# The pooled gates of a hybrid attention block: Silu on ScalarE in place of tanh and a second multiply on VectorE

**Profiler page.** One profiled execution on the slowest core, in us unless ns is written; L12 is line 12 of the kernel. 1 busy time (PEld: TensorE's weight loads), 2 busy tenths in 40 slices (PEclk: granted clock), 3 DMA queues, 4 the chain that ended last, 5 costly groups with the idle time before them and its releaser, 6 DMA issues.

```text
span 333.2 us, 5047 instructions; the slowest of 8 cores (329.6 to 333.2 us)
## 1 busy us (share of the span) xinstructions
PE 319.3 (96%) x1881; PEld 280.7 (84%) x1881; DVE 249.4 (75%) x381; ACT 185.0 (56%) x337; POOL 69.7 (21%) x73
## 2 busy tenths in 40 slices
PE   8889999999999999999999999999989999999990
PEld 6678888888889899999999988788868888888890
DVE  2578988889995797977988989999776874744112
ACT  4588966293854655554826384756546573534112
POOL 0000657400000060622393622000000030301100
PEclk9999999999999999999999999999999999999996
DMA  5899898464765330576457634647699999500044
GB/s 150 280 320 334 281 326 237 123 186 126 226 183 167 120 127 2 146 250 168 139 185 191 192 106 146 182 144 229 211 283 297 342 316 359 162 2 0 0 128 127
DMA packets 20057, 62.43 MB, mean 187 GB/s; under 512 B 2752, under 2 KB 3520, under 8 KB 19904
## 3 DMA queue, kind: packets, MB, share of 16 engines
q1 hardware_dynamic: 19888, 62.10, 60.2%
q10 hardware_dynamic: 144, 0.01, 0.0%
HBM read 60.00 MB, written 2.10 MB: 186 GB/s over the span
## 4 chain that ended last, share of the span: by engine, by line
PE 68%; DVE 8%; DMA 6%; issue 5%; POOL 5%; ACT 4%; SPq 2%; ACTq 0%; POOLq 0%; DVEq 0%
PE ps L1251 14%; PE ps L1149 11%; PE ps L1150 11%; PE ps L1151 11%; PE ps L1252 7%; DMA raw<-in_weights 3%; DMA halo_t<-in_x_halo_t 3%; DVE w L805 2%; PE ps L1175 2%; PE ps L1176 2%; PE ps L1180 2%; POOL s_a L495 2%; PE ps L1210 2%; POOL s_b L495 1%; SPq L419 1%
## 5 line engine op out<-in xcount | busy, mean ns | idle before, releaser
L1251 PE MATMUL ps<-act,w 128*128 128x512 f32 x256 | 91.0, 399 | 0.1
L805 DVE TENSOR_TENSOR w<-raw,w 128x1024 fp32r<-128x1024 f32 x55 | 73.0, 1335 | 14.3 <-ACT w L539 14.2
L539 ACT ACTIVATE w<-raw 128x1024 fp32r<-128x1024 f32 (+1 forms) x61 | 61.8, 1019 | 32.0 <-DMA raw<-in_weights 18.6
L1252 PE MATMUL ps<-act,w 128*128 128x256 f32 x256 | 71.6, 280 | 0.0
L1251 PEld LDWEIGHTS ps<-act,w 128*128 128x128 f32 x256 | 48.1, 188 | 11.7 <-issue 0.3
L1252 PEld LDWEIGHTS ps<-act,w 128*128 128x128 f32 x256 | 48.3, 189 | 0.1
L1149 PE MATMUL ps<-act,w 128*128 128x258 f32 (+3 forms) x128 | 36.6, 286 | 0.0
L1150 PE MATMUL ps<-act,w 128*128 128x258 f32 (+3 forms) x128 | 36.2, 283 | 0.0
L1151 PE MATMUL ps<-act,w 128*128 128x258 f32 (+3 forms) x128 | 36.2, 283 | 0.0
L539 ACT ACTIVATE w<-h 128x1024 fp32r<-128x1024 f32 (+1 forms) x25 | 25.6, 1025 | 16.5 <-PE ps L1252 8.9
L805 DVE TENSOR_TENSOR w<-h,w 128x1024 fp32r<-128x1024 f32 x23 | 29.9, 1305 | 5.5 <-ACT w L539 5.4
(11 more groups left out here) (180 smaller groups left out, 657.3 us busy)
## 6 DMA issues: line engine op xcount, KB each, us to landing
raw<-in_weights SPq DMA_DIRECT2D x59, 512.0 KB, 5.2
h<-in_weights SPq DMA_DIRECT2D x23, 512.0 KB, 6.2
late_raw<-in_weights SPq DMA_DIRECT2D x16, 512.0 KB, 8.5
h<-in_x_own SPq DMA_DIRECT2D x4, 512.0 KB, 5.4
out<-h SPq DMA_DIRECT2D x8, 256.0 KB, 3.4
raw<-in_weights SPq DMA_DIRECT2D x6, 256.0 KB, 6.7
xt<-in_x_t SPq DMA_DIRECT2D x6, 256.0 KB, 13.8
halo_t<-in_x_halo_t SPq DMA_DIRECT2D x4, 256.0 KB, 13.2
```

Of the source, the lines that this page charges most:

```text
L539: return nc.scalar.activation(dst, src, ACT.Copy, scale=scale)
L805: tt(split_slot(n, wl, xw_l), raw_buf(n), split_slot(n, wh, xw_h).bitcast(F32), ALU.subtract).then_inc(w_low, 1)
L1251: mm(ps[:, bank, :], w_h, act[:, k, :, HALO:COLS], start=k == 0, stop=False)
L1252: return mm(ps[:, bank, 0:TOK], w_l, act_h[:, k, HALO:COLS], start=False, stop=k == KT - 1)
```

**Old kernel.**

| What | Value |
|---|---|
| median of 3 runs | 334.31 us |
| the profiled execution: device time | 335.04 us |
| the profiled execution: span of its slowest core (core 4) | 333.2 us |
| spans of the 8 cores | 329.6 to 333.2 us |
| TensorE matmul busy | 319.3 us (96%) |
| VectorE busy | 249.4 us (75%) |
| ScalarE busy | 185.0 us (56%) |
| GpSimd busy | 69.7 us (21%) |

**Reference program.**

```python
hn = rms_norm(h, norm_gain[i])
proj = hn @ w_in[i]
q, k, v, g_attn, u_pool, g_pool = jnp.split(proj, splits, axis=-1)
...
a = swa_sink_attention(q, k, v, attn_sinks[i])
p = multiscale_pool(u_pool, pool_w[i], pool_scale[i])
mix = jnp.concatenate([a * jax.nn.silu(g_attn), p * jax.nn.silu(g_pool)], axis=-1)
h = h + mix @ w_out[i]
```

**Modification.** For the pooled gates (j from 8 to 15) ScalarE now evaluates Silu of the gate itself and writes it to the buffer that held the tanh. VectorE multiplies the pooled tile by it once, and the multiply by tanh + 1 and the wait behind it are gone for these eight tiles. From the third pooled gate on, ScalarE waits until the pooled product of two gates before has been formed, since that product now reads the buffer. The attention gates stay as they were.

```diff
             def gate_tanh(j):
                 act.wait_ge(f_evac, FEATURE_NO["gate", j] + 1)
-                if j >= 2:
-
+                if j >= A_TILES + 2:
+
+                    act.wait_ge(mix_f, j - A_TILES - 1)
+                elif j >= 2:
                     act.wait_ge(g_silu, j - 1)
-                src = mixed[:, j, :] if j < A_TILES else gate[:, j % 2, :]
-                nc.scalar.activation(tanh[:, j % 2, :], src, ACT.Tanh, scale=0.5).then_inc(g_tanh, 1)
+                if j >= A_TILES:
+                    nc.scalar.activation(tanh[:, j % 2, :], gate[:, j % 2, :], ACT.Silu).then_inc(g_tanh, 1)
+                    return
+                nc.scalar.activation(tanh[:, j % 2, :], mixed[:, j, :], ACT.Tanh, scale=0.5).then_inc(g_tanh, 1)
...
             def silu(j):
 
                 dve.wait_ge(g_tanh, j + 1)
-                g = mixed[:, j, :] if j < A_TILES else gate[:, j % 2, :]
-                stt(g, tanh[:, j % 2, :], 1.0, g, ALU.add, ALU.mult).then_inc(g_silu, 1)
-                if j >= A_TILES:
-                    dve.wait_ge(g_silu, j + 1)
-                    dve.wait_ge(y_evac, j - A_TILES + 1)
-                    m = mixed[:, j, :]
-                    stt(m, m, 0.5, g, ALU.mult, ALU.mult).then_inc(mix_f, 1)
+                m = mixed[:, j, :]
+                if j < A_TILES:
+                    stt(m, tanh[:, j % 2, :], 1.0, m, ALU.add, ALU.mult).then_inc(g_silu, 1)
+                    return
+                dve.wait_ge(y_evac, j - A_TILES + 1)
+                tt(m, m, tanh[:, j % 2, :], ALU.mult).then_inc(mix_f, 1)
```

**Predicted.** The prediction took TensorE to bound the pooled gates; 3.5 us less on VectorE, 1.3 us more on ScalarE and about 0 on TensorE gave 334.3 us, range 333.2 to 335.4.

**Effect.** New time over old: 0.9975, so close to no change.

The changed kernel took 333.75 us (median of 20 runs, 332.93 at the least), the kernel before 334.27 us (median of 20 runs, 333.41 at the least). The ratio is 0.9975 with a 95% interval of 0.9966 to 0.9984, so the change is worth about 0.84 us (0.5 to 1.1 us). The medians contain runs in which one die's clock was lower, and the ratio leaves those out; so it is not the quotient of the medians.

What follows compares the result with a forecast made beforehand.

Steps and rivals of the forecast that it cites:

- TensorE bounds the stretch: Pooled gates, 193 to 246 us: TensorE busy 52.32 of 53 us at full clock, VectorE 47.59, ScalarE 30.83.
- some 3.5 us less multiplying: Pooled gates: VectorE loses eight multiplies of 434 ns on average, 3.5 us in all.
- one table load of 1.28 us, once: Before the first pooled gate, near 196 us: Silu needs a second table load of 1.3 us, coming once.
- The feared way, loads around each gate: Silu's table lacks copies or squares: sixteen loads of 1.3 us, 21 us, half reaching TensorE, 345 us; slower by over 2% 0.03.
- VectorE first falls behind by ... about 0.85 us, and the next two gates give back 0.87 us: First pooled gates: load of 1.3 us less first saved multiply delays VectorE, regained before the probabilities TensorE waits for.
- about 0: Net effect on TensorE, its matmuls unchanged; the wait for the probabilities stays about 0.6 us, give or take 0.7.
- The size of the wait: TensorE's wait for the low half of the probabilities, taken as 0.6 us.
- "a shorter VectorE doesn't move" the 0.9 us wait: TensorE's 0.9 us wait for a weight's low half follows weights where VectorE waits for ScalarE, 3.2 us in the stretch.

**Why the prediction was right, and where one step of it failed.**

Forecast were 334.3 us, no change, and 333.2 to 335.4; measured were 333.75 us and a ratio of 0.9975 (0.9966 to 0.9984). The time lay in the range, and a small gain of about 0.84 us stood where nothing was forecast.

**The main cause.** The gain is TensorE's wait for the low half of the probabilities of the attention, together with a smaller wait for a weight's low half shortly ahead of it. VectorE works in program order and runs late there (TensorE waited 0.6 us for it on every core), and it comes to that low half 0.66 us earlier with the change (14.67 to 14.01 us from the weight split ahead of the first pooled gate, on every core). TensorE's stretch between the two attention products around it fell from 19.29 to 18.62 us. The multiplies of the first two pooled gates (8 and 9) bring this. The other six bring TensorE some 0.1 us behind it (from the seventh attention product to the output projection 24.41 to 24.63 us on the eight cores with them alone, 24.68 to 24.79 before), too little for the measured times to show. With the change at gates 8 and 9 alone the stretch was 18.63 us (ratio 0.9985), at gates 10 to 15 alone 19.30 us (ratio 1.0016).

**Right: TensorE bounds the stretch, and a lighter VectorE is worth only what TensorE waits for.** Of some 3.5 us less multiplying, about 0.7 us reached TensorE. From the seventh attention product on TensorE gained 0.06 us up to the output projection and nothing behind it.

**Right: one table load of 1.28 us, once, ahead of the first pooled gate.** The trace has exactly one more load, of 1283 ns, and the attention's last exponentials stand ahead of it. The feared way, loads around each gate, didn't come: squares and copies ran behind Silu without a load, and so did Tanh, where gates 10 to 15 kept it. The Trainium skill ("ScalarE: Activation LUTs", section "What ACT_TABLE_LOAD costs") gives 1283 ns for a load and about 1380 ns more for a drain; the first number is that of this trace, while the second isn't seen here: Silu started 1.31 us after the end of the pass ahead of the load (198.51 against 196.75 + 0.45).

**The step that failed: "VectorE first falls behind by ... about 0.85 us, and the next two gates give back 0.87 us".** Count from the start of `dif_l`, a low half that VectorE forms just ahead of the first gate's multiply, and call the sum of the attention's halves behind that gate `att`. VectorE started the weight split behind the first gate only 0.35 us late (1.53 us after `dif_l`'s start, against 1.18) and ended it 0.20 us ahead (3.04 us against 3.24), and only one more gate (gate 9) stands ahead of the low half of the probabilities. Over the first gate VectorE gained 0.21 us (3.17 to 2.96 us from `dif_l` to `att`), over the second 0.45 us. With one gate in place of two, the forecast's own sum gives VectorE 0.85 - 0.43 = 0.42 us later, and it came 0.66 us earlier: that "about 0" lay so near is in part luck, as one gate too many and a load priced too high work against each other. The load was priced as if VectorE had stood ready for its result. It hadn't: the tanh of the first gate had ended at 196.48 and was read at 197.66, so that 1.2 of the 1.3 us were slack. And the weight split behind it took 2.06 us, against 1.22 for its like elsewhere, because GpSimd divided the probabilities at that moment (the last section has the times); with the load it starts later against that division and takes 1.51 us. With the load alone, both multiplies kept, VectorE needed 14.65 us and TensorE 19.27: nothing was lost there (the time was 1.0013 of before, 0.9999 to 1.0027). That doesn't make the load free. With one product and Tanh, so without a load, VectorE needed 13.18 us, TensorE 18.22, and the kernel took 0.9955 of before (0.994 to 0.997). Once the multiplies are gone, the load costs VectorE 0.83 us and TensorE 0.40 us. The savings and the load don't add up as separate terms, since the wait for the load and the wait beside GpSimd take the same time.

**The size of the wait was too small.** The forecast took 0.6 us for the low half of the probabilities from the list of waits. The stretch without any lateness of VectorE is 18.22 us, so before there were 19.29 - 18.22 = 1.07 us to be had, in two places. At the attention product it was 0.75 us: it started 0.87 us after the start of the matmul ahead, where 0.12 us is possible. The list counts from that matmul's modelled end (0.28 us after its start), which leaves 0.6. The other 0.3 us lay at the first matmul of the next gate's unit, which started 0.32 us after the one ahead of it where 0.12 is possible, and whose follower came 0.34 us behind it where 0.23 is possible. On the core that the forecast read, the list has no wait there. After the change core 0 shows no wait at all, and its product still starts 0.42 us after the matmul ahead.

**Not tested: "a shorter VectorE doesn't move" the 0.9 us wait.** That wait, at the first matmuls of the output projection, stood on core 4 alone before, the core that the forecast read. It stood on no core after, and one core had 1.3 us there with gates 8 and 9 changed alone. It comes and goes between cores, so these runs don't tell what a shorter VectorE does to it.

**Not settled.** The stretches explain 0.73 us of the gain, and the measured 0.84 us has an interval of 0.5 to 1.1 us. With the change at gates 10 to 15 alone the time was 1.0016 of before (1.0 to 1.0033), though none of the three stretches from the sixth attention product to the last matmul was longer by over 0.01 us. The time from the last matmul to the end varied from 7.6 to 9.7 us between cores, and it was not followed up.

**What to carry to other kernels.**

On an engine that works in program order, count only the instructions that stand ahead of the result that the bounding engine next waits for: here two of eight saved multiplies gave 0.67 of the 0.73 us that TensorE gained. A delay of a producer costs a consumer only what exceeds the consumer's own lateness, so look up when the result was ready and when it was read before a delay is priced. And take the size of a wait of TensorE from the starts of its matmuls, against the same pair where nothing is late, since the list of waits showed 0.6 us in one place where 1.07 were to be had in two.

**What the runs showed of the hardware.**

- An instruction of VectorE with two SBUF inputs that starts while GpSimd's division (128x512, 1.22 to 1.24 us) runs is stretched so far that it ends about as if it had begun when the division ended. The same split of 128x1024 took 2.06 us starting 0.98 us ahead of the division's end, 1.51 us starting 0.43 us ahead of it, and 1.31 us where it began first. In that last case it was the division that took 2.02 us. A multiply of 128x256 took 1.15 us there in place of 0.42. The Trainium skill says so ("SBUF — State Buffer", section "SBUF: two separate sides"): the port pair that VectorE and GpSimd share is an exclusive lock, and whoever comes second waits for the whole instruction. These times agree with it, though no run here changed GpSimd's work alone.
